# Norms of the attention loop three tiles ahead, with a reordered start, conv transposes, memory rows and last down group

## The chip, the cores and the metric

The kernel runs on the 8 cores of one Trainium2 chip in one launch. Every core does the same work on its own two sequences of 2048 rows and on their memory rows. The metric is the device time of the slowest core in microseconds (us), the median of several runs.

## The reference

A decoder layer on x of 16 x 2048 x 1024, with 256 memory rows per sequence. Only the order of the parts matters for this change:

```python
h = rmsnorm(x, norm_mix_g[l]); u = h @ w_in[l]              # 1536 columns
y_conv = conformer_conv_mixer(u_conv, ...)                  # GLU, causal conv of width 31, layer norm, SiLU
y_pool = pooling_mixer(u_pool, pool_w[l], pool_scale[l])    # trailing means of 2, 4, 8, 16 rows
x = x + concatenate([y_conv, y_pool]) @ w_out[l]
h = rmsnorm(x, norm_xattn_g[l]); mem_n = rmsnorm(mem, norm_mem_g[l])
x = x + memory_cross_attention(h, mem_n, w_q[l], w_kv[l], w_o[l])   # 4 heads, softmax over 256 rows
h = rmsnorm(x, norm_ffn_g[l])
x = x + conv_ffn(h, w_up[l], ffn_dw_w[l], ffn_dw_b[l], w_down[l])   # silu(gate) * val, 2 x 2816 columns
return rmsnorm(x, norm_final_g)
```

## The kernel before, in words

Rows are worked in 8 blocks of 512 (NB) and 32 tiles of 128 (NTILE), two sequences one after the other. The program of each engine is written out by hand as one stream of instructions: `tensor` (PE, from L259), `scalar` (ACT), `vector` (DVE), `gpsimd` (POOL) and `sync` (SP, which issues most DMAs). An engine does its instructions strictly in that order; semaphores tie the engines together. PSUM has 6 banks for products and 2 for transposes, each taken in rotation, so a product waits until its bank has been read.

*Stage 1.* For each block, PE does four pairs of gate and val chains of 8 matmuls (L285), four pool chains, and behind each pool chain the transposes of a tile of the next block's normed rows (L293). ACT squares and scales the rows (L497, L508), DVE takes the root (L689 to L700) and empties the transposes (L720). Then comes the conv of the block before (L334) and the output product of the block two before (L356, L360). DVE does the glu (L743) and the layer norm of conv outputs (L776); the normed conv outputs are transposed on PE in pairs (`ytrans`, L343): those of block b-2 in stage 1 of block b, one behind the first val chain and one behind the second. At the start, SP loads vectors and pool weights, ACT issues the x tiles, and POOL issues the six column pairs of w_in, each of the first four behind one x tile.

*Between.* After the last conv PE does the last but one conv pair, transposes the normed memory rows (`transposes("mem", i)`), makes the keys, folds w_q into the keys and w_o into the values (VW), and finishes the output products.

*Attention loop over 32 tiles.* PE: scores(t+1), att_out(t-1), probs_t(t), the last being eight transposes of the probabilities (L413). ACT: exps(t) (L546), normed(t+4) (L508), square(t+5) (L497), probs_out(t) (L553). DVE: softmax(t+1) (row maxima, L818), probs_scale(t) (L823, L826), att_add(t-1) (L805), root(t+5). SP: `turn(t+4)`, a DMA transpose of the normed rows into hT2 from which scores(t+4) reads (L1156); `load_att(t+7)`, which waits for the landing of the store of the tile whose place it takes (L1160, L1164); `store_att(t)` (L1167, L1169), which waits for att_add(t). POOL loads the w_down columns in 11 pieces (L1110), piece i behind att_add(2i+2).

*FFN.* Up products (L285), three-tap conv on ACT and DVE (L566, L843, L846), SiLU on ACT (L572), gate products on POOL (L1053). The down product of the block before is interleaved with the up products; for the last block it follows at the end, `down(7, g)` for g of 0 to 7, each of 22 matmuls, the first behind the last gate product.

Of the kernel before, what the change touches and what calls it, by code (L numbers as in the profile page):

```python
# [65 lines left out]
def emit_program(tables, first):  # L66
# [21 lines left out]
    with ExitStack() as st:  # L88
# [69 lines left out]
        wk = alloc([128, KD, D], BF16, o)  # L158
        wqt = alloc([128, KD, D], BF16, o)
        memT = alloc([128, KD, BT], BF16, o)  # L160
        KT = alloc([128, KD, BT], BF16, o)
# [75 lines left out]

        def xrow(i):

            return xbl[:, i, :] if i < 4 else xr[:, i - 4, :]  # L240
# [17 lines left out]
        def tensor(e):  # L258
# [37 lines left out]
            def stage1(b):  # L296
                e.wait_ge(*te.at(("mix", b * 4 + 3)))
                h = hT[:, b % 2]
                for c in range(4):
                    if b == 0:  # L300
                        e.wait_ge(*d_win[c].at(0))
                    bk = bank(("gate", b, c), th_, (b, c))
                    mms(bk[:], [(w_in[:, 2 * c, k, :], h[:, k, :]) for k in range(KD)]).then_inc(*m_gate.ev((b, c)))
                    bk = bank(("val", b, c), glu, (b, c))
                    mms(bk[:], [(w_in[:, 2 * c + 1, k, :], h[:, k, :]) for k in range(KD)]).then_inc(*m_val.ev((b, c)))
                    if b >= 2 and c < 2:
                        ytrans(b - 2, c)
                for g in range(4):
# [4 lines left out]
                    if b + 1 < NB:  # L313
                        transposes("mix", (b + 1) * 4 + g)

# [117 lines left out]
            def down(b, g):  # L433
                if g == 0:
                    if b == 0:
                        e.wait_ge(*d_wdn.at(0))
                    e.wait_ge(*fgt.at((b, NFF - 1)))
                i, hf = g // 2, g % 2
                bk = bank(("dn", b, g), xd, (b, g))
                mms(bk[:], [(actT[b % 2][:, j, i * 128:(i + 1) * 128], wdn[:, j, hf * 512:(hf + 1) * 512]) for j in range(NFF)]).then_inc(*m_dn.ev((b, g)))  # L440
# [16 lines left out]
            for i in range(4):  # L457
                transposes("mem", i)
# [29 lines left out]
        def scalar(e):  # L488
# [111 lines left out]
            for it in range(NB):  # L600
                if it >= 2:
                    squares(it + 1)
                for c in range(4):
# [8 lines left out]
                    if it >= 2 and c >= 2:  # L612
                        silu(it - 2, c - 2)
                for g in range(4):
# [4 lines left out]
                    if it and it + 1 < NB and g < 2:  # L619
                        normed("mix", (it + 1) * 4 + g + 2, xin[:, g + 2, :])  # L620
                        load_next(it + 2, g + 2)
                if it == 2:
                    fold_pool()
            normed("mem", 0, xin[:, 0, :])
            normed("mem", 1, xin[:, 1, :])
            silu(NB - 2, 0)
            silu(NB - 2, 1)
            normed("mem", 2, xin[:, 2, :])
            normed("mem", 3, xin[:, 3, :])
# [15 lines left out]
            for u in range(4):  # L645
                e.wait_ge(*xw.at((NB - 1, 2 * u + 1)))
                square("att", u, xrow(slot(u)))
            for s in range(2):
                for kk in range(KD):
                    e.wait_ge(*m_vw.at((s, kk, 0)))  # L650
                    e.copy(out=VW[:, s, kk, 0:512], in_=PB["vw", s, kk, 0][:]).then_inc(*vwe.ev((s, kk)))
                    u = (s * KD + kk - 4) // 2
                    if kk % 2 == 0 and 0 <= u < 4:
                        normed("att", u, xrow(slot(u)))
            e.wait_ge(*d_xb[slot(4)].at(("att", 4)))
            square("att", 4, xrow(slot(4)))
# [24 lines left out]
            gate_silu(NB * NFF - 1)  # L681
# [4 lines left out]
        def vector(e):  # L686
# [185 lines left out]
            for it in range(NB):  # L872
# [9 lines left out]
                if it + 1 < NB:  # L882
                    for i in range(4):
                        evict("mix", (it + 1) * 4 + i, hT[:, (it + 1) % 2, :, i * 128:(i + 1) * 128], V_GMIX)
                if it == 0:
# [16 lines left out]
            for h in range(2):  # L902
                for i in range(2 * h, 2 * h + 2):
                    evict("mem", i, memT[:, :, i * 128:(i + 1) * 128], V_GMEM)
                for q in range(2 * h, 2 * h + 2):
                    conv_out(NB - 1, q)
# [67 lines left out]
        def gpsimd(e):  # L974
# [147 lines left out]
        def sync(e):  # L1122
# [68 lines left out]
            e.dma_start(out=vecs[:, 0:V_FW], in_=dvec[:, 0:V_FW]).then_inc(*d_gain.ev(0, 16))  # L1191
            e.dma_start(out=vecs[:, V_FW:V_N], in_=dvec[:, V_FW:V_N]).then_inc(*d_vec.ev(0, 16))
# [16 lines left out]
            for t in range(4):  # L1209
                turn(t)  # L1210
# [4 lines left out]
            for t in range(NTILE):  # L1215
                turn(t + 4)
# [109 lines left out]
```

## Time and profile before

| | |
|---|---|
| median of 3 runs | 1690.95 us (1689.72 to 1696.06) |
| the profiled execution | 1690.21 us |
| its span (slowest core, core 2) | 1688.6 us; all cores 1675.4 to 1688.6 |
| busy time of PE | 1591.6 us, 94% |
| busy time of DVE, ACT, POOL | 1135.7, 773.8, 552.6 us |
| mean granted clock of the cores | 0.986 to 0.989 |

Times in the rows are us from the span's start. In a timeline row the first number is the start, the second the length; a bracket holds the idle time of that engine before the row and what released it. PE is TensorE's matmuls, PEld its weight loads, DVE VectorE, ACT ScalarE, POOL GpSimd, SPq the queue of SyncE. The granted clock is 1.00 at 2.4 GHz and 0.50 at 1.2 GHz.

### The profile page before, as it was taken

What the parts mean: (1) busy time and instruction counts of PE and PEld (TensorE: products, weight loads), DVE (VectorE), ACT (ScalarE), POOL (GpSimd) and SP (SyncE); (2) the same over time, 40 slices, a digit from 0 to 9 for tenths busy, and PEclk for the clock granted to TensorE, in tenths of its full rate; (3) what the DMA queues carried; (4) which work ended last, traced back from release to release, by engine and by line L of the source; (5) the groups of instructions that cost most, each with busy time, mean ns of one, the idle gap of its engine ahead of it and who ended that gap; (6) DMA issues with size and microseconds to landing.
All of it is one profiled execution on the core that took longest, in us unless ns stands there. A gap on an engine that the chain in (4) does not pass through costs nothing.

```text
span 1688.6 us, 30011 instructions; the slowest of 8 cores (1675.4 to 1688.6 us)
## 1 busy us (share of the span) xinstructions
PE 1591.6 (94%) x8616; PEld 770.2 (46%) x8616; DVE 1135.7 (67%) x2357; ACT 773.8 (46%) x1555; POOL 552.6 (33%) x798
## 2 busy tenths in 40 slices
PE   4879999998999999989999999999999999999987
PEld 2345555555434444444444444444444444444433
DVE  3656555546556676767977778777786786777754
ACT  3433333321346666646654454544544544444431
POOL 5756665534000000003433333333232343343320
PEclk9989999999999999999999999999999999999999
DMA  8667888858965899857635555546455555564411
GB/s 190 158 138 161 190 201 189 200 122 174 199 144 144 194 219 200 212 146 251 196 128 145 183 160 160 172 154 195 155 161 178 167 160 172 150 175 137 138 53 73
DMA packets 140658, 280.50 MB, mean 166 GB/s; under 512 B 75888, under 2 KB 82032, under 8 KB 139632
## 3 DMA queue, kind: packets, MB, share of 16 engines
q1 hardware_dynamic: 129504, 228.77, 47.3%
q0 software_dynamic: 5808, 30.94, 12.7%
q10 hardware_dynamic: 5184, 18.88, 3.6%
q8 instruction: 72, 1.18, 0.3%
q14 instruction: 90, 0.74, 0.2%
HBM read 240.01 MB, written 59.77 MB: 178 GB/s over the span
## 4 chain that ended last, share of the span: by engine, by line
PE 78%; DVE 7%; DMA 6%; issue 5%; POOL 2%; ACT 2%; DVEq 0%; SPq 0%; ACTq 0%; POOLq 0%
PE pmb L285 68%; DMA t<-x 4%; PE pmb L334 3%; PE pmb L356 3%; PE pmb L360 3%; DVE t L843 2%; DMA x<-t 1%; DVE t L776 1%; DVE t L698 1%; PE ptb L413 1%; PE ptb L293 1%; DVE t L800 1%; ACT t L508 0%; DVE t L700 0%; DVE t L696 0%
## 5 line engine op out<-in xcount | busy, mean ns | idle before, releaser
L285 PE MATMUL pmb<-t,t 128*128 128x512 bf16 x6280 | 1383.8, 382 | 29.0 <-DVE t L720 6.1
L285 PEld LDWEIGHTS pmb<-t,t 128*128 128x128 bf16 x6280 | 613.6, 98 | 767.1 <-issue 53.4
L843 DVE SCALAR_TENSOR_TENSOR t<-pmb,t,t 128x511 f32<-128x511 f32 x352 | 262.0, 744 | 107.9 <-POOL t L1045 82.5
L566 ACT ACTIVATE t<-pmb,t 128x512 f32<-128x512 f32 x352 | 275.0, 784 | 76.4 <-PE pmb L285 76.3
L1053 POOL TENSOR_TENSOR t<-t 128x512 bf16<-128x512 f32 x176 | 232.5, 1321 | 200.8 <-ACT t L572 145.7
L846 DVE SCALAR_TENSOR_TENSOR t<-pmb,t,t 128x510 f32<-128x510 f32 x352 | 263.5, 748 | 38.5 <-DVE t L843 2.3
L497 ACT ACTIVATE t<-t 128x1024 bf16<-128x1024 f32 x132 | 139.4, 1056 | 217.7 <-DVE t L805 173.8
L1045 POOL TENSOR_TENSOR t<-t,t 128x2 f32<-128x2 f32 x264 | 68.2, 258 | 439.4 <-ACT t L566 378.7
L805 DVE TENSOR_TENSOR t<-pmb,t 128x512 f32<-128x512 f32 x192 | 131.6, 688 | 110.9 <-PE pmb L285 76.3
L572 ACT ACTIVATE t<-t 128x512 f32<-128x512 f32 x176 | 110.5, 628 | 73.6 <-DVE t L846 73.4
L565 ACT COPY t<-pmb 128x2 f32<-128x2 f32 x264 | 41.4, 157 | 172.0 <-PE pmb L285 171.9
L515 ACT ACTIVATE t<-pmb 128x512 f32<-128x512 f32 x32 | 19.1, 596 | 164.1 <-PE pmb L285 163.6
L508 ACT ACTIVATE t<-t,t 128x1024 bf16<-128x1024 f32 x68 | 78.0, 1150 | 35.1 <-DVE t L700 26.0
L1110 POOL DMA_DIRECT2D t<-w_down x11 | 5.8, 531 | 243.4 <-DVE t L805 243.4
L698 DVE SCALAR_TENSOR_TENSOR t<-t,t 128x1 f32<-128x1 f32 (+2 forms) x228 | 57.9, 254 | 24.7 <-DVE t L696 1.1
L720 DVE TENSOR_TENSOR t<-ptb,t 128x1024 bf16<-128x1024 bf16 x36 | 43.8, 1224 | 35.3 <-PE ptb L293 35.2
L356 PE MATMUL pmb<-t,t 128*128 128x512 bf16 x256 | 65.7, 379 | 0.0
L360 PE MATMUL pmb<-t,t 128*128 128x512 bf16 x256 | 65.7, 379 | 0.0
L334 PE MATMUL pmb<-t,t 128*128 128x128 bf16 x1152 | 65.6, 219 | 0.0
L334 PEld LDWEIGHTS pmb<-t,t 128*128 128x128 bf16 x1152 | 64.7, 98 | 0.6
L986 POOL TENSOR_TENSOR t<-t 128x396 f32<-128x396 f32 x32 | 33.0, 1032 | 96.9 <-ACT t L522 95.7
L696 DVE TENSOR_TENSOR t<-t 128x1 f32<-128x1 f32 (+2 forms) x228 | 43.9, 193 | 24.3 <-DVE t L693 0.5
(81 smaller groups left out, 964.9 us busy)
## 6 DMA issues: line engine op xcount, KB each, us to landing
t<-wub SPq DMA_DIRECT2D x176, 512.0 KB, 4.5
t<-x SPq DMA_DIRECT2D x124, 512.0 KB, 7.5
x<-t SPq DMA_DIRECT2D x60, 512.0 KB, 6.1
t<-x ACTq DMA_DIRECT2D x32, 512.0 KB, 6.4
out<-t SPq DMA_DIRECT2D x32, 512.0 KB, 5.6
wub<-w_up POOLq DMA_DIRECT2D x22, 512.0 KB, 8.4
t<-w_down POOLq DMA_DIRECT2D x11, 512.0 KB, 9.0
t<-t SPq DMA_DIRECT2D x32, 136.0 KB, 4.8
```

The costliest lines, as they stand in the source:

```text
L285: ins = e.matmul(out, lhsT=l, rhs=r, start=(i == 0), stop=(i == n - 1))
L334: ins = e.matmul(bk[:, k * 128:(k + 1) * 128], lhsT=Z[:, b % 2, ct, 8 - j:136 - j], rhs=convw[:, ct, j].rearrange("p q c -> p (q c)"), sta ...
L356: e.matmul(bk[:], lhsT=plT[b % 3][:, k - 4, i * 128:(i + 1) * 128], rhs=w_out[:, k, hf * 512:(hf + 1) * 512], start=(k == 4), stop=False)
L360: ins = e.matmul(bk[:], lhsT=yT[:, k, i * 128:(i + 1) * 128], rhs=w_out[:, k, hf * 512:(hf + 1) * 512], start=False, stop=(k == 3))
L497: e.activation(out=jk[:], in_=src, func=AF.Square, scale=1.0 / 32.0, accum_out=ssb[:, c:c + 1]).then_inc(*sq.ev((ph, t)))
L508: e.activation(out=hb[:, t % 2, :], in_=src, func=AF.Copy, scale=rstd[:, c:c + 1]).then_inc(*hn.ev((ph, t)))
L566: e.activation(out=aGV[n % NA][:, xi, :], in_=bk[:], func=AF.Identity, scale=vcol(V_FW + ch * 3 + 2), bias=vcol(V_FB + ch)).then_inc(*fa.e ...
L572: e.activation(out=aGV[n % NA][:, 0, :], in_=aGV[n % NA][:, 0, :], func=AF.Silu).then_inc(*fsi.ev((b, j)))
L805: e.tensor_tensor(out=dst, in0=PB[key][:], in1=dst, op=ALU.add).then_inc(*done.ev(key[1:]))
L843: e.scalar_tensor_tensor(out=a[:, 1:512], in0=bk[:, 0:511], scalar=vcol(V_FW + ch * 3 + 1), in1=a[:, 1:512], op0=ALU.mult, op1=ALU.add).th ...
L846: e.scalar_tensor_tensor(out=a[:, 2:512], in0=bk[:, 0:510], scalar=vcol(V_FW + ch * 3 + 0), in1=a[:, 2:512], op0=ALU.mult, op1=ALU.add).th ...
L1053: e.tensor_tensor(out=actT[b % 2][:, j, :], in0=aGV[n % NA][:, 0, :], in1=aGV[n % NA][:, 1, :], op=ALU.mult).then_inc(*fgt.ev((b, j)))
```

## The change

- Conv pairs: for b of 3 and up they stand behind the second and third val chain instead of the first and second; the pair of block 0 (in stage 1 of block 2) stands behind the pool chains. ACT's SiLU follows.
- Memory rows: normed, transposed and emptied inside stage 1 of block 7, where the other blocks handle the next block's rows. Two tensors swap their order in SBUF for it.
- Attention loop: ACT does exps(t), normed(t+3), probs_out(t), square(t+4); DVE's root is that of t+4; SP's turn is that of t+3. Ahead of the loop four squares and roots in two halves, and three norms. For the last tiles the rows of FFN are handled by the same two lists. w_down piece i is behind att_add(2i).
- The last SiLU comes ahead of the "fin" square; the first chain of each down product waits for the last gate product only ahead of its last matmul.
- Start: w_in pair 0 is behind x tile 2, pair 1 behind x tile 3, the other four right after; SP's larger vectors and pool weights are behind x tile 2.

```diff
+        def sqs(t):
+
+            n = NTILE
+            return {n - 4: (n, n + 1), n - 3: (n + 2,), n - 2: (n + 3,), n - 1: ()}.get(t, (t + 4,))
+
+        def norms(t):
+
+            n = NTILE
+            return {n - 3: (n, n + 1), n - 2: (n + 2,), n - 1: (n + 3,)}.get(t, (t + 3,))
...
-                    if b >= 2 and c < 2:
-                        ytrans(b - 2, c)
+                    if b >= 3 and c in (1, 2):
+                        ytrans(b - 2, c - 1)
...
+                    else:
+                        transposes("mem", g)
+                if b == 2:
+                    ytrans(0, 0)
+                    ytrans(0, 1)
...
-                    e.wait_ge(*fgt.at((b, NFF - 1)))
+                    e.wait_ge(*fgt.at((b, NFF - 2)))
...
+                for j in range(NFF):
+                    if g == 0 and j == NFF - 1:
+                        e.wait_ge(*fgt.at((b, j)))
...
-            for i in range(4):
-                transposes("mem", i)
             keys()
...
+                if it == 2:
+                    silu(0, 0)
+                    silu(0, 1)
                     fold_pool()
-            normed("mem", 0, xin[:, 0, :])
-            normed("mem", 1, xin[:, 1, :])
...
-            for u in range(4):
+            for u in range(2):
                 e.wait_ge(*xw.at((NB - 1, 2 * u + 1)))
                 square("att", u, xrow(slot(u)))
+            for u in range(2):
+                e.wait_ge(*xw.at((NB - 1, 2 * u + 5)))
+                square("att", u + 2, xrow(slot(u + 2)))
+                normed("att", u, xrow(slot(u)))
...
             for t in range(NTILE):
                 exps(t)
-                if t + 4 < NTILE:
-                    normed("att", t + 4, xrow(slot(t + 4)))
-                if t + 5 < NTILE + 4:
-                    e.wait_ge(*d_xb[slot(t + 5)].at(ahead(t + 5)))
-                    square(*ahead(t + 5), xrow(slot(t + 5)))
+                for u in norms(t):
+                    if u < NTILE:
+                        normed("att", u, xrow(slot(u)))
                 probs_out(t)
+                for u in sqs(t):
+                    e.wait_ge(*d_xb[slot(u)].at(ahead(u)))
+                    square(*ahead(u), xrow(slot(u)))
...
+                    if n == NB * NFF - 1:
+                        gate_silu(n)
...
-            gate_silu(NB * NFF - 1)
...
             for g in range(8):
+                if g == 5:
+                    root("att", 0, 2)
                 wout_add(NB - 1, g)
...
                     if s == 0 and kk == 1:
-                        root("att", 0, 4)
-            root("att", 4, 1)
+                        root("att", 2, 2)
             softmax(0)
...
-                if t + 4 >= NTILE:
-                    normed(t + 4 - NTILE)
-                if t + 5 < NTILE + 4:
-                    root(*ahead(t + 5), 1)
+                for u in norms(t):
+                    if u >= NTILE:
+                        normed(u - NTILE)
+                for u in sqs(t):
+                    root(*ahead(u), 1)
...
-            for i in range(6):
-                if i < 4:
+            for i in range(4):
+                if i >= 2:
                     e.wait_ge(*d_xin[i].at(("mix", i)))
+                    load_win(i - 2)
+            for i in range(2, 6):
                 load_win(i)
...
-            for i in range(NFF // 2):
-                e.wait_ge(*xo.at((2 * i + 2, 1)))
-                e.dma_start(out=wdn[:, 2 * i:2 * i + 2], in_=dw_down[:, 2 * i:2 * i + 2]).then_inc(*d_wdn.ev(0, 16))
+            for t in range(NTILE):
+                if t >= 1 and t % 2 == 1 and t // 2 < NFF // 2:
+                    i = t // 2
+                    e.wait_ge(*xo.at((t - 1, 1)))
...
+            e.wait_ge(*d_xin[2].at(("mix", 2)))
             e.dma_start(out=vecs[:, V_FW:V_N], in_=dvec[:, V_FW:V_N]).then_inc(*d_vec.ev(0, 16))
...
             for t in range(NTILE):
-                turn(t + 4)
+                for u in norms(t):
+                    turn(u)
                 if t and t + 7 < NTILE:
                     load_att(t + 7)
```

## Rows read from the trace of the kernel before

**Rows 1.** The page's head: span, and busy time, share and instructions of TensorE.

```profile
span 1688.6 us, 30011 instructions; the slowest of 8 cores (1675.4 to 1688.6 us)
PE 1591.6 (94%) x8616; PEld 770.2 (46%) x8616; DVE 1135.7 (67%) x2357; ACT 773.8 (46%) x1555; POOL 552.6 (33%) x798
```

**Rows 2.** Waits of PE: waiter, releaser, us in total, times, longest us.

```profile
PE ptb L343 <- DVE t L776: 20.6, 7, 11.9
```

**Rows 3.** Timeline of the first 60 us, ACT and PE.

```profile
6.04 1.28 ACT L497 ACT_TABLE_LOAD   x1 [6.04 <-DMA t<-x]
...
18.59 1.06 ACT L497 ACTIVATE t<-t 128x1024 bf16<-128x1024 f32 x1 [4.44 <-DMA t<-x]
...
28.82 17.43 PE L285 MATMUL pmb<-t,t 128*128 128x512 bf16 x72 [1.58 <-DVE t L720]
...
48.29 0.61 PE L293 MATMUL ptb<-t,t 128*128 128x128 bf16 x8 [2.03 <-ACT t L508]
```

**Rows 4.** DMA in 0:50: queue's packets, MB, share; issues, KB, median us to landing.

```profile
q10 hardware_dynamic: 1162, 4.24, 30.2%
...
t<-w_in POOLq DMA_DIRECT2D x6, 512.0 KB, 11.1
```

**Rows 5.** Timeline of PE, stage 1 of block 2.

```profile
110.65 1.01 PE L343 MATMUL ptb<-t,t 128*128 128x128 bf16 x8 [11.89 <-DVE t L776]
```

**Rows 6.** Timeline of PE, between conv and keys.

```profile
398.96 1.05 PE L343 MATMUL ptb<-t,t 128*128 128x128 bf16 x16 [0.36 <-DVE t L776]
...
408.35 15.39 PE L285 MATMUL pmb<-t,t 128*128 128x512 bf16 x64 [2.97 <-DVE t L720]
```

**Rows 7.** Timeline of PE, into the attention loop.

```profile
495.24 2.29 PE L285 MATMUL pmb<-t,t 128*128 128x512 bf16 x8 [2.33 <-ACT t L651]
...
511.24 1.01 PE L413 MATMUL ptb<-t,t 128*128 128x128 bf16 x8 [3.60 <-DVE t L826]
```

**Rows 8.** Timeline of the attention loop, PE, ACT and DVE.

```profile
550.85 0.61 PE L413 MATMUL ptb<-t,t 128*128 128x128 bf16 x8
551.29 7.07 PE L285 MATMUL pmb<-t,t 128*128 128x512 bf16 x32
551.60 1.01 ACT L553 COPY t<-ptb 128x1024 bf16<-128x1024 bf16 x1 [1.50 <-PE ptb L413]
552.51 0.48 ACT L546 ACTIVATE t<-pmb,t 128x256 bf16<-128x256 f32 x1
...
558.20 0.61 PE L413 MATMUL ptb<-t,t 128*128 128x128 bf16 x8
...
577.09 1.06 ACT L497 ACTIVATE t<-t 128x1024 bf16<-128x1024 f32 x1 [5.55 <-DMA t<-x]
...
578.34 0.15 DVE L689 TENSOR_SCALAR t<-t 128x1 f32<-128x1 f32 x1 [4.47 <-ACT t L497]
...
581.40 1.29 DVE L818 TENSOR_REDUCE t<-pmb 128x2 f32<-128x512 f32 x2
...
584.01 0.61 PE L413 MATMUL ptb<-t,t 128*128 128x128 bf16 x8 [0.20 <-DVE t L826]
...
749.54 0.61 PE L413 MATMUL ptb<-t,t 128*128 128x128 bf16 x8 [0.83 <-DVE t L826]
```

**Rows 9.** Timeline of PE, last down product.

```profile
1638.32 11.97 PE L285 MATMUL pmb<-t,t 128*128 128x512 bf16 x43 [4.30 <-POOL t L1053]
```

**Rows 10.** DMA issues in 552:553 (with w_down) and 562:563 (without): KB, median us to landing.

```profile
t<-t SPq DMA_TRANSPOSE x1, 10.1
...
t<-t SPq DMA_TRANSPOSE x1, 5.6
```

**Rows 11.** Windows: length; busy us of PE, PEld, DVE, ACT, POOL; granted clock; DMA share; GB/s.

```profile
407.80:411.20 3.40, 2.85 (x7) 1.02 (x8) 1.39 (x3) 0.00 (x0) 0.00 (x0) 0.51 1.08 178
496.60:500.00 3.40, 3.18 (x9) 0.90 (x8) 1.43 (x3) 2.57 (x5) 0.00 (x0) 0.50 0.66 121
577.00:580.20 3.20, 0.00 (x0) 0.03 (x1) 1.13 (x8) 3.12 (x8) 0.00 (x0) 1.00 0.82 140
```

More of the change, by code:

```diff
@@ L436, in down @@
                         e.wait_ge(*d_wdn.at(0))
-                    e.wait_ge(*fgt.at((b, NFF - 1)))
+                    e.wait_ge(*fgt.at((b, NFF - 2)))
                 i, hf = g // 2, g % 2
                 bk = bank(("dn", b, g), xd, (b, g))
-                mms(bk[:], [(actT[b % 2][:, j, i * 128:(i + 1) * 128], wdn[:, j, hf * 512:(hf + 1) * 512]) for j in range(NFF)]).then_inc(*m_dn.ev((b, g)))
+                for j in range(NFF):
+                    if g == 0 and j == NFF - 1:
+                        e.wait_ge(*fgt.at((b, j)))
+                    ins = e.matmul(bk[:], lhsT=actT[b % 2][:, j, i * 128:(i + 1) * 128], rhs=wdn[:, j, hf * 512:(hf + 1) * 512],
+                                   start=(j == 0), stop=(j == NFF - 1))
+                ins.then_inc(*m_dn.ev((b, g)))
             e.wait_ge(*cst.at("ident"))
@@ L611, in scalar @@
                         load_next(it + 2, c - 2)
-                    if it >= 2 and c >= 2:
+                    if it + 1 == NB and c >= 2:
+                        normed("mem", c - 2, xin[:, c - 2, :])
+                    if it >= 3 and c >= 2:
                         silu(it - 2, c - 2)
@@ L621, in scalar @@
                         load_next(it + 2, g + 2)
+                    if it + 1 == NB and g < 2:
+                        normed("mem", g + 2, xin[:, g + 2, :])
                 if it == 2:
+                    silu(0, 0)
+                    silu(0, 1)
                     fold_pool()
-            normed("mem", 0, xin[:, 0, :])
-            normed("mem", 1, xin[:, 1, :])
             silu(NB - 2, 0)
             silu(NB - 2, 1)
-            normed("mem", 2, xin[:, 2, :])
-            normed("mem", 3, xin[:, 3, :])
             for c in range(0, KD, 2):
@@ L651, in scalar @@
                     e.copy(out=VW[:, s, kk, 0:512], in_=PB["vw", s, kk, 0][:]).then_inc(*vwe.ev((s, kk)))
[L652 to L656, printed above, removed]
+                    if (s, kk) == (1, 2):
+                        normed("att", 2, xrow(slot(2)))
             for t in range(NTILE):
                 exps(t)
-                if t + 4 < NTILE:
-                    normed("att", t + 4, xrow(slot(t + 4)))
-                if t + 5 < NTILE + 4:
-                    e.wait_ge(*d_xb[slot(t + 5)].at(ahead(t + 5)))
-                    square(*ahead(t + 5), xrow(slot(t + 5)))
+                for u in norms(t):
+                    if u < NTILE:
+                        normed("att", u, xrow(slot(u)))
                 probs_out(t)
+                for u in sqs(t):
+                    e.wait_ge(*d_xb[slot(u)].at(ahead(u)))
+                    square(*ahead(u), xrow(slot(u)))
             for b in range(NB):
@@ L881, in vector @@
                             root("mem", 0, 4)
-                if it + 1 < NB:
-                    for i in range(4):
+                for i in range(4):
+                    if it + 1 < NB:
                         evict("mix", (it + 1) * 4 + i, hT[:, (it + 1) % 2, :, i * 128:(i + 1) * 128], V_GMIX)
+                    else:
+                        evict("mem", i, memT[:, :, i * 128:(i + 1) * 128], V_GMEM)
                 if it == 0:
@@ L901, in vector @@
                         layernorm(it - 1, g)
[L902 to L906, printed above, removed]
+            for q in range(4):
+                conv_out(NB - 1, q)
             for c in range(1, KD, 2):
@@ L1073, in gpsimd @@
             e.tensor_scalar(out=mask, in0=mask, scalar1=0.5, scalar2=None, op0=ALU.mult).then_inc(*cst.ev("mask"))
-            for i in range(6):
-                if i < 4:
+            for i in range(4):
+                if i >= 2:
                     e.wait_ge(*d_xin[i].at(("mix", i)))
+                    load_win(i - 2)
+            for i in range(2, 6):
                 load_win(i)
@@ L1107, in gpsimd @@
             e.wait_ge(*m_vw.at((1, 7, 1)))
-            for i in range(NFF // 2):
-                e.wait_ge(*xo.at((2 * i + 2, 1)))
-                e.dma_start(out=wdn[:, 2 * i:2 * i + 2], in_=dw_down[:, 2 * i:2 * i + 2]).then_inc(*d_wdn.ev(0, 16))
+            for t in range(NTILE):
+                if t >= 1 and t % 2 == 1 and t // 2 < NFF // 2:
+                    i = t // 2
+                    e.wait_ge(*xo.at((t - 1, 1)))
+                    e.dma_start(out=wdn[:, 2 * i:2 * i + 2], in_=dw_down[:, 2 * i:2 * i + 2]).then_inc(*d_wdn.ev(0, 16))
             for b in range(NB):
@@ L1208, in sync @@
             e.dma_start(out=gffnb[:], in_=dgffn).then_inc(*d_gffn.ev(0, 16))
-            for t in range(4):
+            for t in range(3):
                 turn(t)
```

4 lines of the change are left out of this document (2 added, 2 removed).

## The prediction

> **What bounds the kernel now.** I read the page's head first. TensorE is busy 1591.6 us of a span of 1688.6 [rows 1], so at most 97 us can be won by making it wait less, and any new wait of TensorE is paid in full. The waits of PE come next: beside the start, the largest sum is that of the transposes of conv outputs waiting for VectorE's layer norm, 20.6 us in 7 waits of which one has 11.9 [rows 2]. Then I went through the timeline wait by wait; the change touches most of the places where PE stands still, and one place where it doesn't: the attention loop, in which a tile follows the last after 7.35 us (550.85 to 558.20), nearly all of it matmuls [rows 8]. The profiled execution took 1690.21 us, 1.6 more than its span; the sum is made against it. The median of the three runs is 0.7 us higher. A measurement of this kernel can tell about 0.5%, 8.45 us, from no change.
>
> **The change part by part: what it takes away.**
>
> *Start.* ScalarE starts the first square at 6.04, when x tile 0 has landed, but the fourth at 18.59, for x tile 3; matmuls begin at 28.82 [rows 3]. Beside the x tiles w_in pairs are in flight. In the first 50 us the x queue moved 4.24 MB in 30.2% of the engines' time, 15.1 us, so a 0.5 MB tile costs 1.8 us when alone [rows 4]. With w_in behind tile 2, x tile 3 lands near 6.0 + 3 x 1.8 = 11.4 instead of 18.5: 7 us earlier. The first matmul would be due at 21.9; w_in pair 0 is issued near 6.0 + 2 x 1.8 = 9.6 and a pair takes 11.1 in the median [rows 4], so 20.7: in time by 1 us. The five later pairs are all issued by 11.4, and I take them to keep ahead of matmuls that need 3.9 us a pair (16 of the 72 in 17.43 [rows 3]). I take 6. Bounds: 7, and 0, if w_in comes late or the tiles of block 1, for which PE already waits 2.03 at 48.29 [rows 3], come no earlier. By the Trainium skill, "DMA: Bandwidth & Descriptors", section "Rules for kernel authors", a DMA is issued early and waited for late; holding the weights back speaks against that, and by it the start would gain nothing, a sum 6 us higher.
>
> *The first conv pair.* PE stands 11.89 us before 110.65, for VectorE's layer norm of block 0 [rows 5]. Behind the pool chains the pair comes after five or six chains of eight matmuls (1.77 us each by 32 in 7.07 [rows 8]) that are free to run: 9 us covered. But VectorE's glu of block 2 stands behind that layer norm in its program, and a later gate or val chain needs the bank that glu empties, so part of the wait comes back. I take 5.5, between 3 and 9.
>
> *The five other pairs* (blocks 1 to 5). The row of the wait holds 20.6 - 11.9 = 8.7 us for these and the last pair [rows 2, 6]; one chain later the norm is written, as each wait is under 2 us and a gate and val chain take 3.5. I take 8.3 (7 to 9).
>
> *Memory rows.* From 398.96 to 408.35 PE did 1.05 us of conv transposes and four groups of memory transposes at 0.61 [rows 6, 8]: 9.39 - 1.05 - 2.44 = 5.9 us of waiting. Then the 64 matmuls of keys took 15.39 [rows 6] where 64 cost 14.1 (from 7.07 for 32 [rows 8]), and the granted clock was 0.51 in 407.80:411.20 [rows 11], the lower level, 1.2 GHz: 1.3. Moved into block 7's stage 1, the 32 transposes still cost their 2.4; norms and evictions there take the place that a next block's have in the other seven. Sum 7.2 (5 to 8.5).
>
> *Into attention.* PE waits 2.33 before 495.24 and 3.60 before the first probability transposes at 511.24 [rows 7]. Four norms instead of five, and roots in two halves, stand ahead of softmax(0) on VectorE. A root takes 3.06 from its first instruction to what follows (578.34 to 581.40 [rows 8]); its instructions are so short that one over two columns should be as long as one over four, so splitting costs VectorE 3 us more, beside VW evictions. I take 4 (2 to 6).
>
> *End.* The last SiLU stands behind a "fin" square and its wait, and PE waits 4.30 before 1638.32 for the gate product behind it; then 43 matmuls take 11.97 where 43 x 0.221 is 9.5 [rows 9]. With the SiLU first and 21 of 22 matmuls of the first chain ahead of its wait both go: 4.3 + 2.5 = 6.8 (4.3 to 6.8).
>
> The taken gains are 6 + 5.5 + 8.3 + 7.2 + 4 + 6.8 = 37.8; low ends 21, high ends 46. The earlier w_down loads and the row order in SBUF cost nothing by themselves: TensorE reads w_down only in FFN.
>
> **What it adds: the attention loop.** Before, ScalarE made square(t+5) ahead of probs_out(t), so root(t+5) on VectorE had its input before it needed it. After, square(t+4) stands behind probs_out(t), and root(t+4) at the end of VectorE's turn, ahead of softmax(t+2) and probs_scale(t+1), for VectorE does them in program order. That closes a ring: probability transposes of t (PE), probs_out(t), square(t+4) (ScalarE), root(t+4), softmax(t+2), probs_scale(t+1) (VectorE), transposes of t+1. Its length from rows [rows 8]: from the start of the transposes to probs_out 0.75 (550.85 to 551.60); to ScalarE's next operation 0.91 (to 552.51); and the rest is shown whole where before a square came late behind its x tile: square at 577.09, root at 578.34, transposes at 584.01, 6.92. Together **8.58 us** where PE's work is 7.35. PE's scores of t+2 run beside it. For t = 28 two roots stand in the ring, one more 3.06 (578.34 to 581.40, where softmax starts): 11.65. For t = 29 one root and two norms of FFN rows stand there; I take 9.2, an estimate between 8.58 and 11.65, and for the last, without a root, 7.4. From the first transposes to those of tile 31: 28 x 8.58 + 11.65 + 9.2 + 7.4 = 268.5. Before it was 749.54 - 511.24 = 238.3 [rows 7, 8]. **Cost 30.2.** Bounds: nothing, the last rival; and upward little: ScalarE's four exponentials of t+1, now behind the square, end at 0.75 + 0.91 + 1.25 + 4 x 0.48 = 4.8, and the 16 matmuls of output that need their bank end at 8.4, within the ring by 0.2.
>
> *Turns.* SP's DMA transpose of t+3 now serves scores(t+3), which start in PE's turn t+2, at p(t) + 9.05, p(t) being the start of the transposes of t (8.58 later p(t+1), 0.44 for eight of them). SP issues it behind store_att(t-1), which waits for att_add(t-1): in the microsecond from 552 where p is 550.85 [rows 8, 10]; I take p(t) + 1.5. So 7.55 us are left; before there were 7.35 more. A transpose issued beside a store alone took 5.6; one beside a store and a w_down load 10.1 [rows 10]. Eleven tiles have a w_down load at the same instant, since POOL waits for the event that SP's store waits for. There scores(t+3) begin at p(t) + 11.5 with a landing of 10.0, 32 matmuls take 7.07 [rows 8], and p(t+2) comes at 18.57, that is 9.99 after p(t+1) instead of 8.58: 1.41 x 11 = **15.5**. Bounds 0 (all land as the 5.6) and 15.5 plus what a slower clock may cost, below. SP's load_att waits for the store's landing and stands ahead of the next turn; that turn should still go out within 2 us of its time, and 5.6 covers it.
>
> Sum: 1690.2 - 37.8 + 30.2 + 15.5 = 1698.1. Forecast **1698**; its own range, by the bounds of the gains and half of the turns', 1688 to 1710.
>
> **Rivals.**
>
> *Slower: the clock falls at each late turn.* Where a turn lands late PE stands some 2.5 us of 9.99. After a wait of 2.33 before 495.24 the stretch 496.60:500.00 had a granted clock of 0.50, 1.7 us of work lost; 577.00:580.20, in which PE did nothing, kept 1.00 [rows 7, 11]. So a wait of this length can go either way. If it falls in each of the eleven, 11 x 1.7 = 18.7 more: 1717. It decides once a transpose takes more than 8.6 us from its issue (7.55 and the 1.04 by which 8.58 exceeds the 7.07 + 0.44 of PE's work, rounded). The Trainium skill, "TensorE: Matmul & The Clock Gate", section "HAM oscillation — how this bites in real kernels", tells of loops in which each burst of matmuls starts cold again after a wait for a DMA; by that rule this case is the result; the row with 2.33 us agrees with it, the one with 3.20 does not. Chance 0.20.
>
> *Turns hidden.* Stores and w_down loads come less often per us in a longer loop, and the transposes land in under 8.6: 1698.1 - 15.5 = 1683. For: 5.6 in one row. Against: 10.1 in the other, and w_down is issued at the same instant as before. Chance 0.20.
>
> *The ring doesn't close.* If VectorE had slack that I don't see, intervals stay at 7.35 and the loop's few long ones go too (238.3 - 31 x 7.35 = 10.4): 1690.2 - 37.8 - 10.4 = 1642. For: a tile was bounded by PE's matmuls alone before. Against: VectorE's program order, and 577.09 to 584.01 shows what one late square costs. Chance 0.10.
>
> **How the numbers follow.** Forecast 0.50, rivals 0.20, 0.20, 0.10. Faster by over 0.5% is under 1681.8: all of the last, four tenths of the second (gains at their upper ends), little of the forecast: 0.20. Slower, over 1698.7: all of the first, two fifths of the forecast: 0.40. The same: 0.40. The range leaves out the last rival and the far half of the first: 1680 to 1713.
>
> **What would show it.** In the profile after: intervals of the probability transposes (L413's line) near 8.6, with a wait of about 1.2 on VectorE's L826 each, and the wait row of that pair near 30 us in all; each second one near 10 behind the DMA transpose while w_down loads run; square directly behind probs_out on ScalarE; matmuls from near 22.8; no 11.89 wait in block 2; the wait row of conv transposes under 8; the 64 matmuls of keys in about 14 us. Intervals of 7.35 would make the prediction wrong by its largest term; a first block that still waits for x or w_in would cost the 6.

## The result and the profile after

Seven runs of each kernel: before 1690.55 us in the median, after 1702.97. The ratio is 1.0094, with a 95% interval of 1.0071 to 1.0116: slower by some 16 us, where 1698 was forecast, with 1680 to 1713 as the range. The profiled execution took 1710.78 us, 7.8 above its median; its slowest core is core 7.

One thing has to be known for the numbers below: in some executions of several versions, that of before among them, two or more cores of a die show a lower mean clock and end some 15 us later or more (in the two of these that were profiled, with 0.81 in stage 1), so sums are made by stage, and the ratios, not the medians, leave out the slowest of them.

The head of the page and the waits of TensorE (waiter, releaser, us in total, times, longest us), core 7 after:

```profile
span 1709.2 us, 30042 instructions; the slowest of 8 cores (1682.8 to 1709.2 us)
...
PE 1601.0 (94%) x8616; PEld 770.0 (45%) x8616; DVE 1137.8 (67%) x2369; ACT 774.6 (45%) x1555; POOL 549.2 (32%) x798
```

```profile
PE ptb L428 <- DVE t L849: 28.2, 26, 2.9
PE ptb L303 <- ACT t L526: 26.0, 7, 14.6
PE pmb L295 <- DMA t<-t: 14.9, 8, 3.6
PE pmb L295 <- DVE t L828: 9.5, 4, 7.8
PE pmb L295 <- DVE t L766: 4.0, 1, 4.0
```

Lines have moved: L413 is now L428 (probability transposes), L826 is L849 (scaling of probabilities), L285 is L295, L805 is L828 (adds to the residual), L343 is L358. The waits that answer to [rows 2] are gone: 0.3 us are left of the 20.6 on the layer norm. In their place stand 28.2 us in 26 waits for the scaled probabilities, 14.9 on DMA transposes, and 7.8 in one wait for a residual add.

By stage, the median over the 8 cores of each profiled execution, worked out from the timelines (us):

| stage | before | after | difference |
|---|---|---|---|
| start to the first conv matmul | 87.0 | 86.4 | -0.6 |
| first to last conv matmul | 311.7 | 298.1 | -13.6 |
| last conv to the first probability transposes | 112.7 | 104.4 | -8.3 |
| from those of tile 0 to those of tile 31 | 232.1 | 277.3 | +45.2 |
| from there to the last matmul | 927.6 | 918.9 | -8.7 |

So 31.2 us were won outside the attention loop, and 45.2 lost in it. The ring is seen in the timeline of core 7, PE, ACT and DVE, and answers to [rows 8]:

```profile
585.50 0.61 PE L428 MATMUL ptb<-t,t 128*128 128x128 bf16 x8 [1.08 <-DVE t L849]
...
586.25 1.01 ACT L571 COPY t<-ptb 128x1024 bf16<-128x1024 bf16 x1 [2.08 <-PE ptb L428]
587.16 1.06 ACT L515 ACTIVATE t<-t 128x1024 bf16<-128x1024 f32 x1
...
588.42 0.15 DVE L712 TENSOR_SCALAR t<-t 128x1 f32<-128x1 f32 x1 [1.97 <-ACT t L515]
...
591.48 1.29 DVE L841 TENSOR_REDUCE t<-pmb 128x2 f32<-128x512 f32 x2
...
592.96 0.87 DVE L849 TENSOR_SCALAR t<-t,t 128x256 bf16<-128x256 bf16 x4
...
594.09 0.61 PE L428 MATMUL ptb<-t,t 128*128 128x128 bf16 x8 [0.31 <-DVE t L849]
```

Read it down: transposes 585.50, probs_out 0.75 later, square 0.91 later, root 1.26, softmax 3.06, the next transposes 2.61 later. The sum is 8.59 us; it was 8.58 in the prediction. DVE stands idle 1.97 ahead of the root, since the square waited for probs_out, and PE, which waited 0.60 for a turn in this round, stands idle 0.31 more at its end.

A late turn is seen in the same core: DMA issues in 612:614 (KB, us to landing), then PE's timeline, then windows (length; busy us of PE, PEld, DVE, ACT, POOL; granted clock; DMA share; GB/s):

```profile
t<-w_down POOLq DMA_DIRECT2D x1, 512.0 KB, 8.6
t<-t SPq DMA_TRANSPOSE x1, 11.0
```

```profile
619.85 0.61 PE L428 MATMUL ptb<-t,t 128*128 128x128 bf16 x8 [1.07 <-DVE t L849]
623.97 9.51 PE L295 MATMUL pmb<-t,t 128*128 128x512 bf16 x32 [3.52 <-DMA t<-t]
633.32 0.61 PE L428 MATMUL ptb<-t,t 128*128 128x128 bf16 x8
```

```profile
617.00:620.50 3.50, 2.38 (x17) 1.05 (x14) 3.31 (x10) 1.15 (x1) 0.00 (x0) 1.00 0.89 146
...
623.90:627.30 3.40, 3.33 (x8) 1.17 (x9) 1.43 (x9) 1.56 (x5) 0.00 (x0) 0.50 0.88 292
```

The transpose landed 11.0 us after its issue, beside a w_down load. PE waited 3.52, and its next 32 matmuls took 9.51 instead of 7.07 [rows 8], since the granted clock had fallen from 1.00 to 0.50, that is to 1.2 GHz. That interval is 13.47. The rival of the slower side was thus real, but rarer than in its price: in the loop of this core 32 matmuls took over 8 us behind a wait for a turn at four tiles, not at eleven. The other cores have two to four such tiles each, also behind shorter waits; on core 2 (PE, then a window of the same columns):

```profile
544.19 8.75 PE L295 MATMUL pmb<-t,t 128*128 128x512 bf16 x32 [1.21 <-DMA t<-t]
```

```profile
544.20:547.60 3.40, 3.40 (x9) 1.25 (x10) 1.42 (x9) 2.81 (x10) 0.00 (x0) 0.55 0.96 275
```

Counted from the timelines, of 61 waits for a turn in the loops of the eight cores 24 had the slow 32 matmuls behind them. These 24 tiles are also the only ones of the loop, but for the tile with two roots, whose interval went over 10 us.

The start, PE, answers to [rows 3]:

```profile
22.38 16.84 PE L295 MATMUL pmb<-t,t 128*128 128x512 bf16 x64 [1.58 <-DVE t L743]
...
47.53 1.01 PE L303 MATMUL ptb<-t,t 128*128 128x128 bf16 x8 [5.67 <-ACT t L526]
```

Matmuls begin 6.4 us earlier than on the core of [rows 3], and the next block's first transposes only 0.8 earlier: the wait there grew from 2.03 to 5.67.

### The profile page after: what moved, and what is told of

Its sections match the earlier page's. It is cut to its first block, busy times and chain, and to the rows that moved or that the text cites. A ratio compares the mean times of both kernels' runs of the same rounds, so it can differ in the third digit from the quotient of the medians.

```text
span 1709.2 us, 30042 instructions; the slowest of 8 cores (1682.8 to 1709.2 us)
## 1 busy us (share of the span) xinstructions
PE 1601.0 (94%) x8616; PEld 770.0 (45%) x8616; DVE 1137.8 (67%) x2369; ACT 774.6 (45%) x1555; POOL 549.2 (32%) x798
## 4 chain that ended last, share of the span: by engine, by line
PE 75%; DMA 8%; DVE 6%; issue 5%; ACT 2%; POOL 2%; SPq 1%; DVEq 0%; ACTq 0%; POOLq 0%
PE pmb L295 47%; PE pmb L458 18%; DMA t<-x 4%; DMA t<-t 4%; PE pmb L349 3%; PE pmb L371 3%; PE pmb L375 3%; ACT t L515 1%; DVE t L721 1%; DMA t<-wub 1%; DVE t L719 1%; DVE t L849 1%; DVE t L841 1%; PE ptb L428 1%; PE ptb L303 1%
## 5 line engine op out<-in xcount | busy, mean ns | idle before, releaser
L295 PE MATMUL pmb<-t,t 128*128 128x512 bf16 x4872 | 1095.8, 384 | 43.0 <-DMA t<-t 14.9
L295 PEld LDWEIGHTS pmb<-t,t 128*128 128x128 bf16 x4872 | 476.8, 99 | 621.5 <-issue 81.2
L458 PE MATMUL pmb<-t,t 128*128 128x512 bf16 x1408 | 313.0, 379 | 0.0
L458 PEld LDWEIGHTS pmb<-t,t 128*128 128x128 bf16 x1408 | 137.8, 98 | 166.1
L828 DVE TENSOR_TENSOR t<-pmb,t 128x512 f32<-128x512 f32 x192 | 129.5, 687 | 98.7 <-PE pmb L458 49.1
L571 ACT COPY t<-ptb 128x1024 bf16<-128x1024 bf16 x32 | 32.4, 1012 | 89.2 <-PE ptb L428 89.2
L712 DVE TENSOR_SCALAR t<-t 128x1 f32<-128x1 f32 (+2 forms) x77 | 13.0, 169 | 81.6 <-ACT t L515 81.3
L371 PE MATMUL pmb<-t,t 128*128 128x512 bf16 x256 | 65.7, 379 | 0.0
L375 PE MATMUL pmb<-t,t 128*128 128x512 bf16 x256 | 65.7, 379 | 0.0
```

What stands on the lines that cost most here:

```text
L295: ins = e.matmul(out, lhsT=l, rhs=r, start=(i == 0), stop=(i == n - 1))
L371: e.matmul(bk[:], lhsT=plT[b % 3][:, k - 4, i * 128:(i + 1) * 128], rhs=w_out[:, k, hf * 512:(hf + 1) * 512], start=(k == 4), stop=False)
L375: ins = e.matmul(bk[:], lhsT=yT[:, k, i * 128:(i + 1) * 128], rhs=w_out[:, k, hf * 512:(hf + 1) * 512], start=False, stop=(k == 3))
L458: ins = e.matmul(bk[:], lhsT=actT[b % 2][:, j, i * 128:(i + 1) * 128], rhs=wdn[:, j, hf * 512:(hf + 1) * 512], start=(j == 0), stop=(j == ...
L828: e.tensor_tensor(out=dst, in0=PB[key][:], in1=dst, op=ALU.add).then_inc(*done.ev(key[1:]))
```

## The experiments

**The loop of before in the changed kernel.** The squares, norms, roots, turns and w_down loads of the loop are put back, and with them the squares, roots and norms ahead of it; the rest is as changed.

```diff
-                for u in norms(t):
-                    if u < NTILE:
-                        normed("att", u, xrow(slot(u)))
+                if t + 4 < NTILE:
+                    normed("att", t + 4, xrow(slot(t + 4)))
+                if t + 5 < NTILE + 4:
+                    e.wait_ge(*d_xb[slot(t + 5)].at(ahead(t + 5)))
+                    square(*ahead(t + 5), xrow(slot(t + 5)))
                 probs_out(t)
...
```

> The changed kernel with the attention loop of before (norms four tiles ahead, square ahead of probs_out, the w_down loads two tiles later), all other parts as changed. Theory (the loop's ring costs 30 to 45 us, the other parts give 22 us ahead of the loop and 8 in FFN): intervals of the probability transposes back at 7.35, first one near 490, 1662 us (1655 to 1670). Rival (the loop is not what costs, another part loses what it wins): 1695 or more.

Measured 1679.05 (1669.94 to 1681.69), ratio 0.9924 [0.9892, 0.9955]; of five executions only the profiled one, the fastest, lies inside the expected 1655 to 1670. The loop took 230.7 to 237.2 on the eight cores. Two of the cores had the low clock in stage 1, and these end last. Windows of core 0, then of core 2:

```profile
120.00:160.00 40.00, 37.94 (x275) 22.47 (x278) 20.66 (x43) 13.34 (x22) 26.36 (x30) 0.81 0.65 154
160.00:200.00 40.00, 39.74 (x295) 24.00 (x297) 15.09 (x29) 15.69 (x23) 20.92 (x24) 0.81 0.69 163
...
120.00:160.00 40.00, 38.14 (x313) 22.68 (x311) 23.22 (x58) 13.80 (x23) 24.16 (x28) 1.00 0.74 181
160.00:200.00 40.00, 40.00 (x320) 23.56 (x318) 22.93 (x44) 14.54 (x22) 26.46 (x30) 1.00 0.75 180
```

The six others have spans of 1651.2 to 1665.0, as was expected. So the loop is what costs, and the rest of the change is a gain; by how much stays blurred here by the 15 us of the two cores, and each of the other four executions had two to six such cores.

**The ring alone, in the kernel before.**

```diff
-                if t + 5 < NTILE + 4:
-                    e.wait_ge(*d_xb[slot(t + 5)].at(ahead(t + 5)))
-                    square(*ahead(t + 5), xrow(slot(t + 5)))
                 probs_out(t)
+                if t + 5 < NTILE + 4:
+                    e.wait_ge(*d_xb[slot(t + 5)].at(ahead(t + 5)))
+                    square(*ahead(t + 5), xrow(slot(t + 5)))
```

> The kernel before with one move: in the attention loop square(t+5) stands behind probs_out(t) instead of ahead of it; norms and turns stay four tiles ahead. Theory (the ring probs_t, probs_out, square, root, softmax, scale): intervals of 8.6 instead of 7.35, the loop 31 x 8.59 = 266 instead of some 232, 1724 us (1718 to 1732), and no wait for a turn. Rival (the DMA transposes, now one tile later, are what costs in the change): intervals 7.35, 1691 us.

Measured 1722.77 (1722.48 to 1723.83), ratio 1.0200 [1.0182, 1.0217]. Loop 266.5 to 268.6 on all cores. Waits of PE:

```profile
PE ptb L413 <- DVE t L826: 38.3, 31, 3.6
```

Of the 31 intervals all but the first and the last lie between 8.57 and 9.23 on every core, and no wait for a turn is in the list. One operation, moved behind another, costs 33 us. Here turns are still four tiles ahead, so the rival that blames only the DMA transposes falls.

**The ring opened, three tiles ahead kept.** In the changed kernel the square goes ahead of probs_out:

```diff
-                probs_out(t)
                 for u in sqs(t):
                     e.wait_ge(*d_xb[slot(u)].at(ahead(u)))
                     square(*ahead(u), xrow(slot(u)))
+                probs_out(t)
```

> The changed kernel with one move: square(t+4) ahead of probs_out(t), so the ring is open, while norms and turns stay three tiles ahead. Theory: intervals of 7.35 where the turn lands within 6.3 us of its issue, longer by 1 to 3 us where a w_down load lies beside it; loop 240 to 260, 1678 us (1668 to 1688). Rival (the turns set the intervals): 1700 or more, with PE waiting for the DMA transposes at most tiles.

Measured 1700.4 in the median of the six executions in the ratio (1707.46 in that of all ten), ratio 1.0065 [1.0032, 1.0098]; the profiled execution, with no core under a mean clock of 0.98, 1686.90. The expected 1678 was missed by each of these, its range of 1668 to 1688 by the first two. The loop took 259.1 to 266.6, 263.3 in the median, neither the expected 240 to 260 nor the 232 of before. Waits of PE and part of its timeline, core 6:

```profile
PE pmb L295 <- DMA t<-t: 24.4, 10, 4.3
```

```profile
566.26 7.07 PE L295 MATMUL pmb<-t,t 128*128 128x512 bf16 x32 [2.89 <-DMA t<-t]
573.16 0.61 PE L428 MATMUL ptb<-t,t 128*128 128x128 bf16 x8
573.83 6.85 PE L295 MATMUL pmb<-t,t 128*128 128x512 bf16 x31
580.52 0.61 PE L428 MATMUL ptb<-t,t 128*128 128x128 bf16 x8
582.97 7.07 PE L295 MATMUL pmb<-t,t 128*128 128x512 bf16 x31 [1.84 <-DMA t<-t]
589.87 0.61 PE L428 MATMUL ptb<-t,t 128*128 128x128 bf16 x8
```

Intervals go 7.35, 9.35, 7.35, 9.57: while w_down loads run, tiles with a load are late and those between run at PE's pace; on this core 11 intervals beside the first and the last three are over 8.7. So one tile less of lead costs 31 us by itself (263.3 against 232.1; the w_down loads are also two tiles earlier here, which no run moves alone), and the ring costs 38 by itself (next run). Together they cost 45, since the ring's longer interval gives each turn 1.24 us more: a turn of 8.2, as most beside a load took in the changed kernel, is 1.9 beyond the 6.3 that an interval of 7.35 leaves it, and 0.6 beyond the ring's 7.55, where PE's 1.07 of idle time takes it up. Neither theory stands alone.

**No w_down beside the turns.** All eleven loads wait for the last att_add.

```diff
-                    e.wait_ge(*xo.at((t - 1, 1)))
+                    e.wait_ge(*xo.at((NTILE - 1, 1)))
```

> The changed kernel with all eleven w_down loads behind the last att_add, so that none lies beside a turn. Theory (ring 8.59 always, late turns only beside w_down, 4 to 16 us by core): loop 268 to 272 on every core, 1695 us (1690 to 1699). Rival (the long intervals come from the tile loads and stores of the loop itself and of the other cores): no change, 1703 us. Rival (the clock falls at late turns): the granted clock is under 1 in the loop of the changed kernel and the time falls below 1688.

Measured 1740.97, ratio 1.0298 [1.0277, 1.0320]; the profiled execution 1723.85. The total went the other way, and for a reason that I had not thought of. The loop did as expected: 269.7 to 270.5 on every core, so all of the spread of 274.1 to 284.7 in the changed kernel is turns beside w_down, with the fall of the clock behind some of them. Waits of PE, core 0:

```profile
PE ptb L428 <- DVE t L849: 39.9, 32, 2.9
PE pmb L295 <- DMA t<-wub: 29.0, 1, 29.0
```

No turn is waited for, and without w_down the transposes land in 3.7 us in the median (core 1). But FFN's up weights are then loaded beside the eleven w_down loads of 512 KB, and PE stands 29 us in one wait: FFN 950.5 instead of 918.9. That accounts for the profiled execution; in the others two or four cores had a mean clock under 0.97, against 0.980 or more there, and they took 14 us more at the least. Hiding the turns from the loads in this way is no remedy.

**The parts one by one, in the kernel before.** Pairs alone (the SiLU of block 0 moves with them):

```diff
-                    if b >= 2 and c < 2:
-                        ytrans(b - 2, c)
+                    if b >= 3 and c in (1, 2):
+                        ytrans(b - 2, c - 1)
...
+                if b == 2:
+                    ytrans(0, 0)
+                    ytrans(0, 1)
```

> The kernel before with the conv pairs alone moved (ytrans and the SiLU of block 0). The prediction's terms: 5.5 + 8.3 = 13.8 us; the stage from the first conv to the last took 12.4 us less in the changed kernel while 2.4 us of memory transposes came in, so 14.8. Theory: stage 312 to 297, 1676 us, with all cores at a mean clock of 0.98 or more. Rival (the denser stage 1 makes some cores lose their clock, as cores 0 and 1 of the kernel with the loop of before, at 0.975): the undisturbed cores are 14 us shorter, but in most runs a pair of cores stands at 0.97 to 0.98 and the time is 1685 to 1691.

Measured 1673.48, ratio 0.9892 [0.9847, 0.9937], no core under 0.985. The stage took 296.6 instead of 311.7: 15.1 for a predicted 13.8. The rival about the clock falls for the pairs alone.

The end alone (the diff's two parts for `down` and `gate_silu`):

```diff
+                    if n == NB * NFF - 1:
+                        gate_silu(n)
...
-            gate_silu(NB * NFF - 1)
```

> The kernel before with the last SiLU ahead of the fin square and the first chain of each down product waiting only ahead of its last matmul. Theory: 6.8 us by the prediction, 8 by the FFN stage of the changed kernel (927.5 to 919): 1683 us, all cores above 0.98. Rival (clock loss comes with any shorter kernel): cores at 0.975.

Measured 1682.78, ratio 0.9945 [0.9928, 0.9962]: FFN 920.3 instead of 927.6, 7.3 for a predicted 6.8.

The start alone (w_in as shown, and SP's wait for x tile 2):

```diff
-                if i < 4:
+                if i >= 2:
                     e.wait_ge(*d_xin[i].at(("mix", i)))
+                    load_win(i - 2)
```

> The kernel before with w_in behind x tiles 2 and 3, and SP's vectors and pool weights behind tile 2. The prediction's term: 6 us, 1684.5. Theory now (the tiles of block 1 land at 41 as before, and PE waits 5 us more at the end of block 0): first matmul 6 us earlier, but first conv less than 1 us earlier, 1690 us. All cores above 0.98; rival (cores that start alike are what lowers the clock): a pair of cores at 0.975.

Measured 1693.00, ratio 0.9996 [0.9977, 1.0014]: nothing. PE, slowest core:

```profile
24.85 15.39 PE L285 MATMUL pmb<-t,t 128*128 128x512 bf16 x63 [1.58 <-DVE t L720]
...
49.28 1.01 PE L293 MATMUL ptb<-t,t 128*128 128x128 bf16 x8 [6.69 <-ACT t L508]
```

Memory rows alone (their norms and evictions move with the transposes):

```diff
+                    else:
+                        transposes("mem", g)
...
-            for i in range(4):
-                transposes("mem", i)
             keys()
```

> The kernel before with the memory rows as a ninth block in stage 1 of block 7. The prediction's term: 7.2 us, 1683. Theory now (the output product of block 6 then waits for its fourth residual tile, whose load lands beside w_q and w_v, 3 to 8 us on most cores): from the last conv to attention 112.7 to some 105 with 2.4 more in stage 1, 1686 us (1683 to 1689), a new wait of PE on the residual add. Rival (no such wait): 1681 to 1684.

Measured 1691.86, ratio 0.9989 [0.9965, 1.0013]: nothing that can be told, where 7.2 was predicted. PE, then DVE, on core 6:

```profile
438.78 3.57 PE L285 MATMUL pmb<-t,t 128*128 128x512 bf16 x8 [7.85 <-DVE t L805]
...
437.94 1.29 DVE L805 TENSOR_TENSOR t<-pmb,t 128x512 f32<-128x512 f32 x2 [11.73 <-DMA t<-x]
```

From the last conv to attention it took 110.4 instead of 112.7, and the stage before that 313.3 instead of 311.7. The wait moved: PE comes earlier to the fold of w_q, whose banks are held by the output product of block 6, whose add waits for a residual tile that has not landed. The trace of before did not show that transfer, since PE came later than it did.

**The residual tile freed.** With the loop of before, w_v is loaded only when that tile is there:

```diff
             e.wait_ge(*m_k.at(KD - 1))
+            e.wait_ge(*d_xr[3].at((NB - 2, 3)))
             e.dma_start(out=wv[:], in_=dw_v).then_inc(*d_wv.ev(0, 16))
```

> The changed kernel with the attention loop of before and the w_v load behind the landing of the fourth residual tile of block 6. Theory (that tile's load takes 34 us only beside w_q and w_v): the wait of PE on the residual add near 420, 3 to 8 us on most cores of the kernel with the loop of before, is under 2; last conv to attention 108 to 103; with all cores at 0.98 or more 1655 us (1648 to 1664), with a pair of cores at 0.975 15 more. Rival (the shuffles, stores and w_q alone delay the tile): wait as before, 1660 or more with undisturbed cores.

Measured 1673.90, ratio 0.9930 [0.9910, 0.9949], with the four cores of one die at a mean clock of 0.976 to 0.977; 1655 was expected, or 15 more with such cores. From the last conv to attention: 102.4 to 104.8 on all cores, where the run without this wait had 102.8 to 114.4; the expected 103 came. DMA issues in 386:391 of the changed kernel, then in 401:406 of this one (KB, median us to landing):

```profile
t<-x SPq DMA_DIRECT2D x2, 512.0 KB, 28.6
```

```profile
t<-x SPq DMA_DIRECT2D x3, 512.0 KB, 20.6
```

The wait on the add is no longer among the waits of PE. A tile of 0.5 MB still takes 21 us beside w_q, but it is in time.

**The same with the start of before**, which is then a kernel with pairs, memory rows, end, the freed tile and the old loop:

> The kernel of e6 with the start of before (w_in behind tiles 0 to 3, vectors at once). Theory (the start is worth nothing: first matmul 5 us later, first conv the same): within 2 us of e6 where the clocks are alike. Rival by clock (the shared start makes pairs of cores lose their clock in stage 1): no core under 0.98 here, some at 0.975 in e6.

Edit: the hunks of POOL's w_in loads and of SP's vectors are taken back.

```diff
-            for i in range(4):
-                if i >= 2:
+            for i in range(6):
+                if i < 4:
                     e.wait_ge(*d_xin[i].at(("mix", i)))
-                    load_win(i - 2)
-            for i in range(2, 6):
                 load_win(i)
```

Measured **1659.51** (1654.83 to 1669.67), ratio 0.9856 [0.9809, 0.9902]: the lowest ratio of all versions, some 1.4% under the kernel before and 2.4% under the changed one. The 14 us to the run above are not the start's: in the profiled executions, the four cores of that run at 0.988 or more have spans of 1646.9 to 1654.5, the eight here 1644.6 to 1653.3, and start to first conv took 86.7, so the changed start gives nothing here too. Whether it makes the low clock of stage 1 more frequent is not settled. All nine executions with the changed start and the old loop had cores at 0.977 or less, of the four here one had; but three of the seven of the kernel before in the same session had such cores too, and the start alone, put into it, had no core under 0.98 in the executions of its ratio.

**Pairs and end together** (their two diffs):

```diff
+                    if b >= 3 and c in (1, 2):
+                        ytrans(b - 2, c - 1)
...
+                    if n == NB * NFF - 1:
+                        gate_silu(n)
```

> The kernel before with the conv pairs and the end alone. Theory (the terms add): 18 + 9 less than before by the two single runs, 1664 us (1659 to 1669). Rival (a part of the gain is given back where both are in): 1670 or more.

Measured: ratio 0.9867 [0.9829, 0.9904], from two of four executions (1659.33, which was profiled, and 1666.07). The ratio is 22 us for an expected 27, with the expected value inside its interval. Stages 296.2 and 919.5: both gains are there whole. Its interval and that of the version above overlap, so the ratios don't tell which of the two is faster; by stages, the one above needs 9.4 less from the last conv to attention (102.4 against 111.8) and 2.1 more in the stage before it.

**The changed kernel without its start** (the same hunks taken back, the loop as changed):

```diff
-                if i >= 2:
+                if i < 4:
                     e.wait_ge(*d_xin[i].at(("mix", i)))
```

> The changed kernel with the start of before, all else as changed, the ring of the attention loop too. Theory (start 0, as measured alone): 1703 us, within 3 us of the changed kernel. The prediction's term: 6 us more, 1709.

Measured 1705.62, ratio 1.0114 [1.0075, 1.0153], against 1.0094 with it: no difference, so the start is worth nothing in the changed kernel either.

## Why the prediction came out as it did

The direction held and the time fell inside the range, but the change was about twice the one summed: +7.9 was summed, some +14 by stages and +16 by the ratio was measured. The mechanism that decided, the ring, was read from three rows of the old trace to within 0.01 us. But four terms were off, and partly cancelled. The narrower range of 1688 to 1710 doesn't follow from its own bounds either: the ends of the gains with half to all of the turns give 1682 to 1715.

- *Start, 6 taken, 0 measured.* The step that failed is "I take 6". Its own lower bound said why: the tiles of block 1 come no earlier. The median of the first product matmul went from 28.3 to 23.0, that of the first conv from 87.0 to 86.4. By the Trainium skill, "DMA: Bandwidth & Descriptors", section "Rules for kernel authors", the sum would have lacked these 6; the runs agree with that sum, though what they show is a second set of tiles that shares the transfers: x tile 3 of block 1 was squared at 41.61 after the change, having waited 2.62 for its landing, and at 41.17 before it, and PE waited for the norms.
- *Pairs, 13.8 taken, 15.1 measured* alone; right, and the rest of the ratio's 18 us lies within its interval.
- *Memory rows and the way into attention, 7.2 + 4 taken, 6 measured* (8.3 less 2.4 of transposes that moved into stage 1, where the stage table holds them). The mechanism was right on cores 0 and 4, where the stage fell to 97.0 and 97.5, some 13 less than before by the same count. With the tile freed and the old way into attention it took 103.5 in the median: 6.8 less, for the 7.2 of the memory rows. No run moves the way into attention alone; the 6 between 103.5 and those two cores are an estimate of it. What was not foreseen is the residual tile: waits of 0.9 to 7.83 us, on seven of the eight cores. The prediction asked what is late next only for block 2's pair, not here.
- *End, 6.8 taken, 7.3 measured alone*: right.
- *Ring, 30.2 taken, 38.1 measured* (270.2 without late turns, less 232.1). The length of the ring was right, the base was not: 238.3 was that of the slowest core and held 6 us of late tiles of its own, which the other seven mostly lack. The intervals at the end, 11.59, 9.13 and 7.32 on core 0, stand against 11.65, 9.2 and 7.4. In the kernel before with the square moved alone the loop took 267.7, 2.5 less, as its last turns hold one root each.
- *Turns, 15.5 taken, 7.1 measured* (277.3 less 270.2; 4 to 14.5 by core). I took a landing of 10.0 for each of eleven. On the profiled core they took 8.0 to 11.1, and only the four over about 8.6, the threshold of the prediction, made an interval longer. So the step "1.41 x 11" failed: what came was not eleven short delays at the full clock but two to four long ones a core with the clock down. On core 7 the four groups of 32 matmuls that took over 8 us instead of 7.07 make 7.2 of the 14.4 by which its loop is longer than without w_down beside the turns.

The two errors of 8 us in the loop cancel: 45.7 taken, 45.2 measured. That is luck in the sum, and for the turns the mechanism was in part another one. The slower rival came in part: the clock fell behind 24 of the turns waited for, not behind eleven on each core. By the Trainium skill, "TensorE: Matmul & The Clock Gate", section "HAM oscillation — how this bites in real kernels", each burst after a wait for a DMA would start cold. The traces agree in part: the 32 matmuls after the wait of 3.52 took 9.51 instead of 7.07, but 37 of the 61 waits for a turn in the changed loop had no such fall behind them, and the tiles of the ring, which wait 1.1 each for VectorE and keep 7.07, show none. With the ring open, on the profiled core, even the waits of 1.29 to 3.18 kept 7.07, and only two of 3.33 and 4.30 had a fall behind them; there PE had no wait in the tiles between. So a wait's length alone doesn't decide it in these traces. The rival that turns are hidden came for most tiles, and the one in which the ring doesn't close fell.

## What to carry to other kernels

Moving one operation behind another on an in-order engine can close a ring through other engines; its length can be summed from rows of a trace where that operation once came late, and it is paid in every turn of the loop. Cutting the lead of a prefetch is a cost of its own, which a slower loop hides: undoing only one of the two here would have left most of the loss. And a gain ahead of a stage can be lost to the next transfer that the engine meets, so that transfer has to be looked for; one that lands while its reader is still late is in no list of waits.

## What the runs showed of the hardware

A 0.5 MB tile took 34.1 us from issue to landing beside two 2 MB weight loads that another engine had issued (an x tile issued at 390.0; the add that waited for it began at 424.24), and some 4 in the attention loop. Here a small urgent transfer beside large ones was slowed by them: with one of the two held back, three such tiles took 20.6 in the median. A DMA transpose took 3.7 us in the median without w_down in the loop and 5.3 with it, 8.0 to 11.1 beside a w_down load (core 7 of the changed kernel).

A granted clock of 0.81, neither of the two levels of [rows 11], held for over 100 us of stage 1 on some cores. By the Trainium skill, "TensorE: Matmul & The Clock Gate", section "Seeing it yourself", a current limit takes all four cores of a die to 13/16, which is 0.81. The traces agree in one run and not in another: in the run with the residual tile freed all four cores of one die had it, in the run with the loop of before cores 0 and 1 had it and 2 and 3 did not. A window of core 4 of the former:

```profile
120.00:160.00 40.00, 37.94 (x277) 22.52 (x279) 20.84 (x43) 13.80 (x23) 26.56 (x30) 0.81 0.61 155
```
